# First block head by head, its copies shared by two engines, and one conv gate placed ahead of a scan

## The edit

In block 0 TensorE finishes both halves of F of one head before the next head, and V is made head by head, one PSUM bank for each head, with the transposes of the x of block 1 placed between the heads of V and Q. The copies of V are shared: VectorE takes heads 0 and 1 (`v_v` counts them), ScalarE heads 2 and 3. On ScalarE the squares of x for block 1 move between the tanh and log steps, and the tanh table is loaded by a one-column activation ahead of the first head. On VectorE the normalisations of block 1 stand among the scans of block 0. The transposes of k (`k_tokens`) and their copies of block 0 move into the loop, between the F projections of block 1. GpSimd issues x tiles 4 to 7 earlier among the weights. In every turn of the loop the taps and gate of conv group 0 move from behind the fourth scan and `k_inverse(j + 1, 1)` to ahead of them, and `k_inverse(j + 1, 2)` moves behind `update(j, 2)`, `head_norm(j, 1)` ahead of `taps(j, 1)`.

```diff
@@ -201,7 +202,9 @@
                 return hT_ready(4 * j + i)
-            return {GF: a_tanh, GV: a_v, GQ: v_q, GU: a_u, GGC: v_cu, GGB: v_y, "sc": v_scm, "o": v_on,
+            if kind == GV:
+                return (v_v, i + 1) if n <= 2 else (a_v, n - 2)
+            return {GF: a_tanh, GQ: v_q, GU: a_u, GGC: v_cu, GGB: v_y, "sc": v_scm, "o": v_on,
                     "so": a_ors, "sc2": a_crs, "k": a_kt}[kind], n
@@ -297,19 +300,15 @@
+                bank, prev = ps.put((GV, 0, h))
+                if prev:
+                    pe.wait_ge(*read(prev))
                 pe.wait_ge(d_wp[4 + h], 16)
                 for i in range(4):
-                    if h == 0:
-                        bank, prev = ps.put((GV, 0, i))
-                        if prev:
-                            pe.wait_ge(*read(prev))
-                    else:
-                        bank, _ = ps.get((GV, 0, i))
                     for k in range(8):
-                        ins = pe.matmul(bank[:, h * 128:(h + 1) * 128], hT[0][:, k, i * 128:(i + 1) * 128],
+                        ins = pe.matmul(bank[:, i * 128:(i + 1) * 128], hT[0][:, k, i * 128:(i + 1) * 128],
                                         wp[:, 4 + h, k, :], start=(k == 0), stop=(k == 7))
-                    if h == 3:
-                        ins.then_inc(ps.full, 1)
+                ins.then_inc(ps.full, 1)
@@ -348,7 +347,9 @@
                 if i == 0:
-                    pe.wait_ge(a_v, 4 * j + 4)
+                    pe.wait_ge(a_v, 4 * j + 2)
+                if i == 0 and j == 0:
+                    pe.wait_ge(v_v, 2)
                 pe.wait_ge(a_kt, 4 * j + i + 1)
@@ -403,26 +404,24 @@
                 transposes(t)
-            for hf in range(2):
-                for h in range(4):
-                    forget_half(h, hf)
             for h in range(4):
-                first_values(h)
+                forget_half(h, 0)
+                forget_half(h, 1)
+            first_values(0)
+            transposes(4)
+            first_values(1)
+            first_values(2)
+            transposes(5)
+            first_values(3)
             inproj(0, GQ, 0)
-            transposes(4)
+            transposes(6)
             inproj(0, GQ, 1)
-            transposes(5)
+            transposes(7)
             inproj(0, GQ, 2)
             inproj(0, GQ, 3)
-            transposes(6)
-            k_tokens(0, 0)
-            transposes(7)
-            for i in range(1, 4):
-                k_tokens(0, i)
             for j in range(NB - 1):
                 for i in range(4):
-                    if j:
-                        k_tokens(j, i)
+                    k_tokens(j, i)
                     inproj(j + 1, GF, i)
@@ -588,6 +587,12 @@
+            def first_v(h):
+                bank, full = ps.get((GV, 0, h))
+                act.wait_ge(ps.full, full)
+                act.copy(out=vbf[0][:, :, h * 128:(h + 1) * 128],
+                         in_=bank[:].rearrange("p (i c) -> p i c", i=4)).then_inc(a_v, 1)
+
             def copy_v(j, i):
@@ -691,36 +696,36 @@
             rstd_x(2)
-            copy_hT(0)
             square_x(3)
             rstd_x(3)
+            copy_hT(0)
             copy_hT(2)
             act.wait_ge(v_pd, 1)
             act.activation(out=pd[:, 0:4], in_=pd[:, 0:4], func=AF.Exp).then_inc(a_exp, 1)
-            for h in range(4):
-                tanh_f(0, h)
-            for h in range(4):
-                log_f(0, h)
-            copy_v(0, 0)
-            copy_v(0, 1)
+            act.activation(out=pd[:, 24:25], in_=epsb[:], func=AF.Tanh).then_inc(a_tab, 1)
+            tanh_f(0, 0)
+            tanh_f(0, 1)
+            square_x(4)
+            tanh_f(0, 2)
+            tanh_f(0, 3)
+            log_f(0, 0)
+            log_f(0, 1)
+            square_x(5)
+            log_f(0, 2)
+            log_f(0, 3)
             exps(0, 0)
-            copy_v(0, 2)
-            copy_v(0, 3)
-            square_x(4)
+            copy_hT(4)
+            first_v(2)
+            square_x(6)
             exps(0, 1)
-            square_x(5)
+            first_v(3)
+            square_x(7)
             exps(0, 2)
-            copy_hT(4)
+            copy_hT(6)
             exps(0, 3)
-            square_x(6)
-            square_x(7)
-            copy_hT(6)
-            for i in range(4):
-                copy_k(0, i)
             for j in range(NB - 1):
                 for i in range(4):
-                    if j:
-                        copy_k(j, i)
+                    copy_k(j, i)
                     if j and i == 1:
@@ -839,6 +844,12 @@
+            def first_v(h):
+                bank, full = ps.get((GV, 0, h))
+                dve.wait_ge(ps.full, full)
+                dve.tensor_copy(out=vbf[0][:, :, h * 128:(h + 1) * 128],
+                                in_=bank[:].rearrange("p (i c) -> p i c", i=4)).then_inc(v_v, 1)
+
             def scan(j, h):
@@ -1007,9 +1018,9 @@
             normalise(1)
-            copy_hT(1)
             normalise(2)
             normalise(3)
+            copy_hT(1)
             copy_hT(3)
@@ -1025,24 +1036,26 @@
             dve.wait_ge(v_pd, 4)
+            normalise(4)
+            first_v(0)
             scan(0, 0)
+            first_v(1)
+            normalise(5)
             scan(0, 1)
+            copy_hT(5)
+            normalise(6)
             scan(0, 2)
             k_inverse(0, 0)
+            q_decayed(0, 0)
+            normalise(7)
             scan(0, 3)
-            normalise(4)
             k_inverse(0, 1)
-            normalise(5)
+            q_decayed(0, 1)
+            copy_hT(7)
             k_inverse(0, 2)
-            q_decayed(0, 0)
-            copy_hT(5)
+            q_decayed(0, 2)
             k_inverse(0, 3)
-            q_decayed(0, 1)
-            q_decayed(0, 2)
-            normalise(6)
             q_decayed(0, 3)
-            normalise(7)
-            copy_hT(7)
             for j in range(NB - 1):
@@ -1059,15 +1072,15 @@
                 head_norm(j, 0)
+                taps(j, 0)
+                gate_y(j, 0)
                 scan(j + 1, 3)
                 k_inverse(j + 1, 1)
-                taps(j, 0)
-                gate_y(j, 0)
-                k_inverse(j + 1, 2)
                 gate_u(j, 1)
                 update(j, 2)
+                k_inverse(j + 1, 2)
+                head_norm(j, 1)
                 taps(j, 1)
-                head_norm(j, 1)
                 gate_y(j, 1)
@@ -1176,15 +1189,17 @@
                 load_x(t)
-            for i in range(8):
+            for i in range(4):
                 load_wp(i)
             load_x(4)
             load_x(5)
-            for i in range(8, 12):
+            for i in range(4, 8):
                 load_wp(i)
             pool.wait_ge(v_xn, 2)
             load_x(6)
             load_x(7)
+            for i in range(8, 12):
+                load_wp(i)
             for i, g in enumerate(WG):
```

More of the change, by code:

```diff
@@ L75, in build_nc @@
         pp = sb("pp_sb", [128, 32], F32)
-        pd = sb("pd_sb", [128, 24], F32)
+        pd = sb("pd_sb", [128, 25], F32)
         cb = sb("cb_sb", [128, 256], BF16)
@@ L155, in build_nc @@
         v_mix, v_add, v_fin = sem("v_mix"), sem("v_add"), sem("v_fin")
+        v_v = sem("v_v")
         p_halo = sem("p_halo")
```

## The computation

```python
h = rmsnorm(x, norm_gain[l])                       # x: (8, 2048, 1024) float32
proj = jnp.einsum('bsd,dc->bsc', h, w_in[l])       # 1024 -> 4096 columns
q, f_logit, i_in, z_a, u, gate_b, gate_c, z_b = jnp.split(proj, splits, axis=-1)
f = lb + (1.0 - lb) * jax.nn.sigmoid(f_logit)
log_f = jnp.log(f); k = 1.0 - f
o_a = hgrn2_chunkwise(q, log_f, k, i_in)           # 4 heads, S_t = diag(f_t) S_{t-1} + k_t v_t^T, o_t = S_t^T q_t
o_a = grouped_rmsnorm(o_a, hgrn_norm_gain[l], 4) * jax.nn.silu(z_a)
y_b = gate_b * causal_depthwise_conv(gate_c * u, conv_w[l])     # width 3
o_b = grouped_rmsnorm(y_b, conv_norm_gain[l], 8) * jax.nn.silu(z_b)
x = x + jnp.einsum('bsc,cd->bsd', jnp.concatenate([o_a, o_b], -1), w_out[l])
return rmsnorm(x, final_norm_gain)
```

## The kernel as it stood

| | before |
| --- | --- |
| time, median of 3 runs | 362.12 us (361.26 to 362.83) |
| the profiled execution's own time | 362.05 us |
| span of its slowest core | 360.5 us (all cores 355.1 to 360.5) |
| granted TensorE clock, by core | 0.976 to 0.990 |
| PE (TensorE matmul) busy | 318.0 us, 88% |
| DVE (VectorE) busy | 239.6 us, 66% |
| ACT (ScalarE) busy | 228.8 us, 63% |
| chain that ended last | PE 66%, DVE 11%, issue 10%, ACT 9%, DMA 2% |

### Profiler output for the unedited kernel

One profiled execution on the slowest core, in us unless ns is written; L12 is line 12 of the kernel. 1 busy time (PEld: TensorE's weight loads), 2 busy tenths in 40 slices (PEclk: granted clock), 3 DMA queues, 4 the chain that ended last, 5 costly groups with the idle time before them and its releaser, 6 DMA issues.

```text
span 360.5 us, 6533 instructions; the slowest of 8 cores (355.1 to 360.5 us)
## 1 busy us (share of the span) xinstructions
PE 318.0 (88%) x1853; PEld 163.3 (45%) x1884; DVE 239.6 (66%) x408; ACT 228.8 (63%) x437; POOL 38.9 (11%) x94
## 2 busy tenths in 40 slices
PE   0299578998999999998999999989999999986992
PEld 0289243543444555554444545544444445542440
DVE  3524870688985664789975673979756568884455
ACT  3629944796777445897686447885664245786463
POOL 8510220001110021001120010000000111000000
PEclk9999698999999999999999999999999999998997
DMA  6999999995241423500233222000103244400114
GB/s 163 228 206 223 204 184 207 191 179 97 58 118 39 138 88 137 128 1 3 71 104 100 78 118 116 2 1 3 58 0 118 61 175 129 108 1 1 60 58 175
DMA packets 10258, 37.20 MB, mean 103 GB/s; under 512 B 1264, under 2 KB 1392, under 8 KB 9456
## 3 DMA queue, kind: packets, MB, share of 16 engines
q0 software_dynamic: 3744, 14.22, 21.0%
q1 hardware_dynamic: 6336, 22.55, 19.9%
q10 hardware_dynamic: 144, 0.02, 0.0%
HBM read 38.94 MB, written 8.39 MB: 131 GB/s over the span
## 4 chain that ended last, share of the span: by engine, by line
PE 66%; DVE 11%; issue 10%; ACT 9%; DMA 2%; DVEq 1%; POOL 0%; ACTq 0%; POOLq 0%
PE ps L294 35%; PE ps L399 14%; PE ps L319 6%; DMA xa<-x 2%; DVE xn L831 2%; PE ps L273 2%; PE ps L309 2%; PE tr L257 1%; ACT Rbf L627 1%; DVE bb L847 1%; PE tr L331 1%; PE sx L342 1%; ACT sa L528 1%; ACT sx L642 1%; ACT sa L682 1%
## 5 line engine op out<-in xcount | busy, mean ns | idle before, releaser
L294 PE MATMUL ps<-hT,wg 128*128 128x512 bf16 x625 | 145.4, 382 | 4.7 <-ACT sa L682 3.8
L294 PEld LDWEIGHTS ps<-hT,wg 128*128 128x128 bf16 x640 | 61.6, 98 | 74.6 <-issue 7.6
L294 PE MATMUL ps<-hT,wp 128*128 128x512 bf16 x217 | 54.0, 398 | 5.0 <-DVE yb L949 4.5
L399 PE MATMUL ps<-wout,mixT 128*128 128x512 bf16 x249 | 56.7, 379 | 0.9 <-DVE mixT L966 0.6
L399 PEld LDWEIGHTS ps<-wout,mixT 128*128 128x128 bf16 x256 | 24.7, 98 | 29.3 <-issue 2.2
L294 PEld LDWEIGHTS ps<-hT,wp 128*128 128x128 bf16 x224 | 21.9, 101 | 30.4 <-issue 9.9
L682 ACT ACTIVATE sa<-ps 128x512 f32<-128x512 f32 x32 | 18.7, 597 | 19.1 <-PE ps L294 15.6
L319 PE MATMUL ps<-wp,hT 128*128 128x512 bf16 x96 | 22.7, 379 | 0.0
L880 DVE CAST_PREDICATED scm<-cb_sb,sx 128x512 bf16<-128x512 uint16 x16 | 10.9, 686 | 17.7 <-PE sx L342 17.7
L627 ACT ACTIVATE Rbf<-Tst,dec 128x128 bf16<-128x128 f32 x60 | 19.0, 391 | 2.5 <-DVE Tst L897 2.5
L257 PE MATMUL tr<-cb_sb,xn 128*128 128x128 bf16 x80 | 6.9, 236 | 15.0 <-DVE xn L831 14.9
(11 more groups left out here) (135 smaller groups left out, 488.0 us busy)
## 6 DMA issues: line engine op xcount, KB each, us to landing
wg<-w_g POOLq DMA_DIRECT2D x5, 1024.0 KB, 45.2
xa<-x SPq DMA_DIRECT2D x9, 512.0 KB, 5.3
bb<-x SPq DMA_DIRECT2D x8, 512.0 KB, 3.9
on<-x SPq DMA_DIRECT2D x8, 512.0 KB, 5.8
out<-on SPq DMA_DIRECT2D x8, 512.0 KB, 2.7
out<-bb SPq DMA_DIRECT2D x7, 512.0 KB, 2.7
wp<-w_p POOLq DMA_DIRECT2D x12, 256.0 KB, 18.9
wout<-w_out POOLq DMA_DIRECT2D x1, 2048.0 KB, 71.4
```

The source lines that it names most:

```text
L294: ins = pe.matmul(bank[:], w, hT[j % 2][:, k, :], start=(k == 0), stop=(k == 7))
L399: ins = pe.matmul(bank[:], mixT[:, k, i * 128:(i + 1) * 128], wout[:, k, hf * 512:(hf + 1) * 512], start=(n == 0), stop=(n == 7))
```

## Forecast, written ahead of the run

The prediction took TensorE to set the kernel's end, with 66% of the chain that ended last. It summed 362.1 - 3.3 (block 0) - 0.7 (conv gate) = 358.1 us, range 355.0 to 361.5.

## Timing with the edit

The kernel now needs 0.57% less time.

The changed kernel took 360.08 us (359.56 to 360.26), before 362.12 us: a ratio of 0.9943, with a 95% interval of 0.9924 to 0.9961. The direction was the one forecast, the size half of it: 2.0 us instead of 4.0.

The account below looks back on a forecast made before the run.

Parts of the forecast that it names:

- The term of the loop: Conv gate in the turns: TensorE's 1.65 us first-turn wait goes, most returns as waits for square and second gate; 0.7 us gain.
- the large move: In the loop: taps and gate ahead of the fourth scan move that scan back about 3.4 us with their waits.
- The term of block 0: End of block 0: F of block 1 starts near 52.5 us, 3.3 us earlier, and everything behind it moves with it.
- The four waits of 0.8 to 2.1 us: End of block 0: TensorE would have several waits of 1 to 2 us where it had one of 4.32 us.
- VectorE as the limit: Block 0: VectorE becomes the limit, with two copies of V and four normalisations among its scans.
- One step towards it: Block 0: tanh comes after one head, table load of 1.28 us leaves the path; first scan starts 1 to 3 us sooner.
- the half clock after the long wait: End of block 0: eight matmuls take 3.62 us, where later sixteen do; another 1.8 us goes to the lower clock.
- the feared one: Split waits keep TensorE at the lower clock through Q; together with the late scan's ScalarE delay, 365 us; slower 0.10.

## Afterwards

### Why the prediction was half right

The main cause of the measured 2.0 us: block 0's new order is worth 3.7 us (alone, with the loop as before, the kernel took 358.12 us against 361.82), and one step of the loop's new order, the head norm of tile 1 ahead of the taps of conv group 1, takes 2.3 us back (with that step alone put back, the changed kernel took 357.76 us instead of 360.08). The two add to 1.4 us; the interval of the measured gain is 1.4 to 2.8 us. The measured time lies in the forecast's range of 355.0 to 361.5 us, but of its two terms, 3.3 us for block 0 and 0.7 us for the loop, only the first came.

**The term of the loop was wrong in sign.** The forecast counted 0.7 us of gain for the gate of group 0 ahead of the fourth scan: a wait of 1.65 us would go, and most of it return as waits for the square of that group and for the second gate, that of group 1. The wait went, the others came, and together they were larger: the three turns took 236.7 us instead of 234.4, and the kernel before with only the loop's new order took 364.16 us instead of 361.82. What the forecast said of the large move was right: it reckoned the fourth scan 3.4 us later, and it came 3.0 us later (18.47 us behind the first scores of the turn instead of 15.50). The step that failed is that it put nothing down for the small swap beside it. VectorE takes its steps in order; here are its rows in the first turn of the changed kernel:

```profile
83.09 0.68 DVE L877 SCALAR_TENSOR_TENSOR kinv<-tt,em 128x512 bf16<-128x512 f32 x1
84.38 0.69 DVE L923 TENSOR_TENSOR on<-ob,rso 128x512 f32<-128x512 f32 x1 [0.61 <-ACT rso L651]
84.99 0.48 DVE L945 TENSOR_SCALAR yb<-cu,pp_sb 128x512 f32<-128x512 f32 x1
...
87.35 0.69 DVE L960 TENSOR_TENSOR yb<-ps,yb 128x512 f32<-128x512 f32 x1
```

ScalarE's rows of the same time say why `rso`, the factor of the head norm, is late (`csq` is the square):

```profile
81.63 0.63 ACT L618 ACTIVATE em<-bb 128x512 f32<-128x512 f32 x1 [2.65 <-DVE kinv L877]
...
83.68 0.60 ACT L651 ACTIVATE rso<-sx 128x512 f32<-128x512 f32 x1
84.17 0.62 ACT L665 ACTIVATE csq<-yb 128x512 bf16<-128x512 f32 x1
```

The scan and the first `k_inverse` now come later, so ScalarE idles 2.65 us in front of the exponentials, and `rso` and the square stand behind them. With head norm 1 in front, taps 1, which had all they need, wait 0.61 us too, and the second gate, which TensorE needs for Q, comes that much later. With head norm 1 behind taps 1 the same stretch of VectorE has no such idle time:

```profile
81.95 0.68 DVE L877 SCALAR_TENSOR_TENSOR kinv<-tt,em 128x512 bf16<-128x512 f32 x1
82.56 0.48 DVE L945 TENSOR_SCALAR yb<-cu,pp_sb 128x512 f32<-128x512 f32 x1
...
84.80 0.68 DVE L923 TENSOR_TENSOR on<-ob,rso 128x512 f32<-128x512 f32 x1
85.40 0.68 DVE L960 TENSOR_TENSOR yb<-ps,yb 128x512 f32<-128x512 f32 x1
```

Nothing else differs between the two kernels, and the 0.61 us stands in each of the three turns, 1.8 of the 2.2 us that the turns differ by. On TensorE the difference shows as two waits: that for the second gate, 1.4 us in the three turns, is gone with the step put back, and that for a SiLU fell from 0.9 to 0.2 us. The head norm waits only because the late scan makes `rso` late; the swap without the late scan was not run. The Trainium skill (TensorE: Matmul & The Clock Gate, section "Architectural detail: the array is 16× 32×32, not 1× 128×128") says that ScalarE and VectorE are strict first-in, first-out queues; the trace agrees, by the 0.61 and 2.65 us in which ready steps stood behind a waiting one.

**The square was not the bottleneck.** The longest new wait of TensorE was that for the square, 1.1 to 1.4 us a turn. With the square moved ahead of the late exponentials this wait disappeared, the wait for the second gate became 1.7 to 1.9 us, and the time was 360.30 us. The two waits hang on one chain, and only the one that ends last counts. The same fits with the gate of group 0, moved ahead on its own, being neither gain nor loss (357.85 us, against 358.12 us with the old order of the loop): most of what TensorE wins at the first gate (4.5 us of waits in all) it waits for at the square (3.8 us).

**The term of block 0 was right in size.** Forecast were 3.3 us and F of block 1 near 52.5 us; it started at 51.87 us, and 3.7 us came. The four waits of 0.8 to 2.1 us were as forecast, and so was VectorE as the limit: from 40 to 50 us it was busy for 9.5 us.

**One step towards it was wrong.** The first scan was to start 1 to 3 us sooner, because the tanh could follow the first head. The first tanh did come sooner, at 23.30 us instead of 26.85, and without a table load in front of it. The scan started at 32.51 us instead of 31.15, behind a normalisation and a copy of V, and then waited 0.74 us more for the log:

```profile
28.65 1.28 DVE L836 SCALAR_TENSOR_TENSOR xn<-mixT,rstd,gbc 128x1024 bf16<-128x1024 f32 x1 [7.01 <-POOL rstd L1167]
31.07 0.69 DVE L850 CAST vbf<-ps 128x512 bf16<-128x512 f32 x1 [1.14 <-PE ps L309]
32.51 1.22 DVE L858 TENSOR_TENSOR_SCAN bb<-smask,bb 128x512 f32<-128x512 bf16 x1 [0.74 <-ACT bb L610]
```

ScalarE's rows show what set it:

```profile
29.28 0.60 ACT L588 ACTIVATE tt<-ps 128x512 f32<-128x512 f32 x1 [1.15 <-PE ps L276]
29.89 1.28 ACT L610 ACT_TABLE_LOAD   x1
31.19 1.52 ACT L610 ACTIVATE bb<-tt,pd_sb 128x512 f32<-128x512 f32 x2
```

In both kernels the log of the first head stands behind the tanh of all four. The fourth tanh waited for the last matmuls of F, and a table load of 1.28 us followed it, as before. So the end of F sets the first scan in either order: the scan came 3.49 us behind the first matmul of V, before 3.22 us. On the slowest core F itself took 9.60 us instead of 8.33, which is most of the 1.4 us.

The gain comes from elsewhere, so that the size came out near is in part luck. The first normalisation of block 1's x starts at 28.65 us in what was idle time of VectorE, where it started at 39.86; and the transposes of k, which took turns with their copies ahead of F of block 1, now stand between the F projections, where TensorE waits once for a copy, 0.70 us, after the 1.60 us for the first `k_inverse` results. This is read from the traces; no run took these moves one by one.

**The clock was a part, and not the feared one.** The forecast counted 1.8 us for the half clock after the long wait, and feared that the split waits would keep the clock down. They did not: the granted clock was 1.00 from 30 to 70 us on every core of the changed kernel, where before the stretch from 40 to 50 us had 0.66 to 0.83. With the same order of block 0, three other kernels (the old loop, the two smaller moves put back, the head norm alone put back) each had one core at 0.83 in that stretch. It cost them nothing: with the old loop's kernel, sixteen matmuls took 5.30 us there instead of 3.62, the wait of 1.60 us for `k_inverse` behind them was gone, and the way from V to the first scores was 31.3 us, as in the changed kernel.

Spare matmuls in the old kernel's idle time, which shorten no other engine's work, gave 1.7 us by themselves (360.15 against 361.82 us). The other 2.0 us of the 3.7 are the shorter chain: from the first matmul of V to the first scores the kernel with spare matmuls took 33.4 us on every core and the changed kernel 31.3, both at a granted clock of 1.00. The split is not sharp, as the spare matmuls may themselves have held up the start of F by some 0.6 us. The Trainium skill (TensorE: Matmul & The Clock Gate, section "What's actually happening") has it that the throttled state is the default and activity releases it. The trace agrees: after 4.32 us of idle time eight matmuls took 3.62 us, and after the same time filled with spare ones 1.89 us.

### What to carry to other kernels

On an engine that takes its steps in order, a swap of two neighbours is a change of its own: ask of each moved step which of its inputs comes last, and keep what waits for another engine behind what is ready and wanted. When a wait of the bottleneck engine is removed, look for the next resource that it needs and for when that is ready before counting the gain; here the wait for the first gate went and waits for the square and the second gate came in its place. Two changes made together can hide each other: a gain of 3.7 us and a loss of 2.3, each measured alone, looked like one small gain of 2.0.

### What the hardware showed that was not expected

The granted clock differs between cores that run the same program. Before, all cores had the same wait of 4.3 us, but the granted clock from 40 to 50 us was 0.83 on four cores and 0.66 or 0.70 on the other four, and two of the eight had 0.83 once more from 50 to 60 us. From the first matmul of V to the first scores they took 33.8 to 36.2 us, the longest on a core with both. As the metric is the slowest core, the worst of the eight counts.

The last block shows it once more: TensorE waits 2.9 us there for the first SiLU, in every kernel; on the slowest core of the changed kernel the 40 matmuls after it took 10.48 us, on a core of the kernel with block 0's change alone 8.79 us, and on another core of that same run 11.74 us:

```profile
327.25 10.48 PE L297 MATMUL ps<-hT,wg 128*128 128x512 bf16 x40 [2.92 <-ACT sa L687]
```

```profile
323.12 8.79 PE L297 MATMUL ps<-hT,wg 128*128 128x512 bf16 x40 [2.92 <-ACT sa L687]
```

```profile
324.25 11.74 PE L297 MATMUL ps<-hT,wg 128*128 128x512 bf16 x40 [2.91 <-ACT sa L687]
```
